# Decoder layer with routed experts: order of the routing work on VectorE and TensorE

### What is the reference?

```python
def moe_ffn(h, w_router, router_bias, w_gate, w_up, w_down):
    t = h.reshape(n_tok, d)                                        # 512 x 1024
    scores = jax.nn.sigmoid((t @ w_router).astype(jnp.float32))    # 64 experts in 8 groups
    sel = scores + router_bias.astype(jnp.float32)
    group_score = jnp.sum(lax.top_k(sel.reshape(n_tok, N_EXPERT_GROUPS, EXPERTS_PER_GROUP), 2)[0], axis=-1)
    best_group = jnp.argmax(group_score, axis=-1)
    in_group = (jnp.arange(N_EXPERTS) // EXPERTS_PER_GROUP)[None, :] == best_group[:, None]
    _, idx = lax.top_k(jnp.where(in_group, sel, MASK_VALUE), TOP_K)        # two experts a token
    wts = jnp.take_along_axis(scores, idx, axis=-1)
    wts = wts / jnp.sum(wts, axis=-1, keepdims=True)
    # tokens sorted by expert into padded blocks, one expert a block
    hid = jax.nn.silu(xb @ w_gate[e]) * (xb @ w_up[e])             # per block
    ys = hid @ w_down[e]
    out = zeros.at[row_tok].add(ys * row_w[:, None])
```

### What was edited?

The sigmoid and the choice of experts are made in two parts: for tiles 0 to 2 and then for tile 3. The group maxima of tiles 0 to 2 stand ahead of VectorE's copy of tile 3's h2T, the rest of their choice behind it. TensorE multiplies the two counts ahead of the ranks, with a semaphore of their own. The number of pairs and the expert of each block are written ahead of the row positions, and the pair weights are computed behind the list of rows.

```diff
@@ TensorE, after the last tile's logits @@
             pe.wait_ge(hot_ready, 1)
+            pe.matmul(bank[5][0:N_EXP, 0:1], hot_sum[:, NT - 1, :], ones[:, 0:1], start=True, stop=True)
+            pe.matmul(bank[4][:, 0:N_EXP], ones[:], hot_sum[:, NT - 1, :], start=True, stop=True).then_inc(counted, 1)
             pe.matmul(bank[3][:, 0:NT * N_EXP], upper_strict[:], both_hot[:].rearrange("p i e -> p (i e)"), start=True, stop=False,
                       skip_group_check=True)
             pe.matmul(bank[3][:, N_EXP:NT * N_EXP], ones[:], hot_sum[:, 0:NT - 1, :].rearrange("p i e -> p (i e)"), start=False, stop=True,
-                      skip_group_check=True)
-            pe.matmul(bank[4][:, 0:N_EXP], ones[:], hot_sum[:, NT - 1, :], start=True, stop=True)
-            pe.matmul(bank[5][0:N_EXP, 0:1], hot_sum[:, NT - 1, :], ones[:, 0:1], start=True, stop=True).then_inc(ranked, 1)
+                      skip_group_check=True).then_inc(ranked, 1)
             pe.wait_ge(nbc_ready, 1)
             ...
@@ ScalarE @@
+            def score(tiles):
+                act.wait_ge(routed, tiles.stop)
+                act.activation(scores[:, tiles, :], bank[2][:, N_EXP * tiles.start:N_EXP * tiles.stop].rearrange("p (i e) -> p i e", e=N_EXP),
+                               ACT.Sigmoid).then_inc(scored, 1)
             sum_squares(3)
+            score(slice(0, NT - 1))
             h2T_out(3)
-            act.wait_ge(routed, NT)
-            act.activation(scores, bank[2][:, 0:NT * N_EXP].rearrange("p (i e) -> p i e", i=NT), ACT.Sigmoid).then_inc(scored, 1)
+            score(slice(NT - 1, NT))
@@ VectorE @@
             norm_tile(3)
+            def group_scores(tiles):
+                dve.wait_ge(scored, 1 if tiles.start == 0 else 2)
+                n, own = tiles.stop - tiles.start, range(tiles.start, tiles.stop)
+                d(dve.tensor_tensor(sel[:, tiles, :], scores[:, tiles, :], over(bc[:, B_RB:B_RB + N_EXP], n), ALU.add))
+                for i in own:
+                    for g in range(GROUPS):
+                        (d if (i, g) == (own[-1], GROUPS - 1) else d.free)(dve.max(best8[:, GROUPS * i + g, :], sel[:, i, 8 * g:8 * g + 8]))
+            def choose(tiles):
+                ...
+                d(dve.tensor_tensor(grp_score[:, tiles, :], best[:, tiles, :, 0], best[:, tiles, :, 1], ALU.add))
+                for i in own:
+                    last_tile(i)(dve.max(top8[:, i, :], grp_score[:, i, :]))
+                for i in own:
+                    last_tile(i)(dve.max_index(top_i[:, i, :], top8[:, i, :], grp_score[:, i, :]))
+                ...
+                d(dve.tensor_tensor(both_hot[:, tiles, :], hot[0][:, tiles, :], hot[1][:, tiles, :], ALU.add))
+                for i in own:
+                    if i == 0:
+                        d(dve.tensor_copy(hot_sum[:, 0, :], both_hot[:, 0, :]))
+                    else:
+                        d(dve.tensor_tensor(hot_sum[:, i, :], hot_sum[:, i - 1, :], both_hot[:, i, :], ALU.add), hot_ready if i == NT - 1 else None)
+            early, late = slice(0, NT - 1), slice(NT - 1, NT)
+            group_scores(early)
             h2T_out(3)
-            dve.wait_ge(scored, 1)
-            ...
-            for s in range(2):
-                d(dve.tensor_tensor(picked[:], hot[s], scores, ALU.mult))
-                d(dve.tensor_reduce(pair_s[:, :, s], picked[:], AX_X, ALU.add))
-            d(dve.tensor_reduce(pair_z, pair_s, AX_X, ALU.add))
-            d(dve.reciprocal(pair_z, pair_z))
-            d(dve.tensor_tensor(pair_s, pair_s, along(pair_z, 2), ALU.mult))
+            choose(early)
+            group_scores(late)
+            choose(late)
             d(dve.memset(endc[:], 0.0))
-            dve.wait_ge(ranked, 1)
+            dve.wait_ge(counted, 1)
             ...
             d(dve.tensor_tensor_scan(blk_end[:], ones[:, 0:N_EXP], n_blk_e[:], 0.0, ALU.mult, ALU.add))
-            d(dve.tensor_scalar(n_pairs_f[:], blk_end[0:1, N_EXP - 1:N_EXP], 0.5, 0.25, ALU.mult, ALU.add))
-            d(dve.tensor_scalar(n_pairs[:], n_pairs_f[:], ROUND, ROUND, ALU.add, ALU.subtract), plan_ready)
             dve.wait_ge(ends_done, 1)
             d(dve.tensor_copy(endc[:], bank[5][0:N_EXP, 0:1]))
             d(dve.tensor_scalar(ended, iota_blk[0:N_EXP, 0:N_BLK], endc[:, 0:1], None, ALU.is_ge), ended_ready)
+            d(dve.tensor_scalar(n_pairs_f[:], blk_end[0:1, N_EXP - 1:N_EXP], 0.5, 0.25, ALU.mult, ALU.add))
+            d(dve.tensor_scalar(n_pairs[:], n_pairs_f[:], ROUND, ROUND, ALU.add, ALU.subtract), plan_ready)
+            dve.wait_ge(owners_done, 1)
+            d(dve.tensor_scalar(blk_exp[:], bank[4][0:1, 0:N_BLK], float(N_EXP - 1), None, ALU.min), plan_ready)
             ...
+            dve.wait_ge(ranked, 1)
             ranks = bank[3][:, 0:NT * N_EXP].rearrange("p (i e) -> p i e", i=NT)
             d(dve.tensor_tensor(at_row, ranks, over(n_blk_e[:], NT), ALU.add))
             ...
-            dve.wait_ge(owners_done, 1)
-            d(dve.tensor_scalar(blk_exp[:], bank[4][0:1, 0:N_BLK], float(N_EXP - 1), None, ALU.min), plan_ready)
             ...
             d(dve.tensor_scalar(row_list[:, LIST_PAIR:2 * LIST_PAIR], bank[2][:, LIST_PAIR:2 * LIST_PAIR], 2.0 * T, None, ALU.add), list_ready)
+            for s in range(2):
+                d(dve.tensor_tensor(picked[:], hot[s], scores, ALU.mult))
+                d(dve.tensor_reduce(pair_s[:, :, s], picked[:], AX_X, ALU.add))
+            d(dve.tensor_reduce(pair_z, pair_s, AX_X, ALU.add))
+            d(dve.reciprocal(pair_z, pair_z))
+            d(dve.tensor_tensor(pair_s, pair_s, along(pair_z, 2), ALU.mult))
```

More of the change, by code:

```diff
@@ L397, in build @@
         router_loaded, routed, scored = sem("router_loaded"), sem("routed"), sem("scored")
-        hot_ready, ranked, nbc_ready, ends_done, ended_ready, owners_done = (
-            sem("hot_ready"), sem("ranked"), sem("nbc_ready"), sem("ends_done"), sem("ended_ready"), sem("owners_done"))
+        hot_ready, counted, ranked, nbc_ready, ends_done, ended_ready, owners_done = (
+            sem("hot_ready"), sem("counted"), sem("ranked"), sem("nbc_ready"), sem("ends_done"), sem("ended_ready"), sem("owners_done"))
         plan_ready, list_terms, list_added, list_ready = sem("plan_ready"), sem("list_terms"), sem("list_added"), sem("list_ready")
@@ L1630, in _ @@
             norm_tile(3)
-            h2T_out(3)
-            dve.wait_ge(scored, 1)
[L1635 to L1656, removed]
-            for s in range(2):
-                (d if s else d.free)(dve.tensor_tensor(hot[s], over(iota_exp[:], NT), along(top_f[:, :, s], N_EXP), ALU.is_equal))
@@ new lines, in choose @@
+            def choose(tiles):
+                n, own = tiles.stop - tiles.start, range(tiles.start, tiles.stop)
+                last_tile = lambda i: d if i == own[-1] else d.free
+                best = best8[:].rearrange("p (i g) m -> p i g m", i=NT)
+                d(dve.tensor_tensor(grp_score[:, tiles, :], best[:, tiles, :, 0], best[:, tiles, :, 1], ALU.add))
[3 more added lines that the diff above has]
+                    last_tile(i)(dve.max_index(top_i[:, i, :], top8[:, i, :], grp_score[:, i, :]))
+                d(dve.tensor_copy(top_f[:, tiles, :], top_i[:, tiles, :]))
+                d(dve.tensor_tensor(grp_pen[:, tiles, :], over(iota_grp[:], n), along(top_f[:, tiles, 0], GROUPS), ALU.not_equal))
+                d(dve.tensor_scalar(grp_pen[:, tiles, :], grp_pen[:, tiles, :], NEG, None, ALU.mult))
+                groups = sel[:, tiles, :].rearrange("p i (g e) -> p (i g) e", g=GROUPS)
+                d(dve.tensor_tensor(groups, groups, along(grp_pen[:, tiles, :].rearrange("p i g -> p (i g)"), 8), ALU.add))
+                for i in own:
+                    last_tile(i)(dve.max(top8[:, i, :], sel[:, i, :]))
+                for i in own:
+                    last_tile(i)(dve.max_index(top_i[:, i, :], top8[:, i, :], sel[:, i, :]))
+                d(dve.tensor_copy(top_f[:, tiles, :], top_i[:, tiles, :]))
+                for s in range(2):
+                    (d if s else d.free)(dve.tensor_tensor(hot[s][:, tiles, :], over(iota_exp[:], n), along(top_f[:, tiles, s], N_EXP), ALU.is_equal))
+                d(dve.tensor_tensor(both_hot[:, tiles, :], hot[0][:, tiles, :], hot[1][:, tiles, :], ALU.add))
+                for i in own:
+                    if i == 0:
+                        d(dve.tensor_copy(hot_sum[:, 0, :], both_hot[:, 0, :]))
+                    else:
+                        d(dve.tensor_tensor(hot_sum[:, i, :], hot_sum[:, i - 1, :], both_hot[:, i, :], ALU.add), hot_ready if i == NT - 1 else None)
```

### Where does the old version spend its time?

How to read it: one execution, slowest core, us unless ns; L and a number is a source line. 1 busy time by engine, 2 the same in 40 slices (tenths; PEclk the granted TensorE clock), 3 DMA queues, 4 the chain that set the end, 5 groups by cost and what they waited for, 6 DMA issues and landing times.

```text
span 1725.0 us, 14127 instructions
## 1 busy us (share of the span) xinstructions
PE 1462.2 (85%) x5173; PEld 743.3 (43%) x5173; DVE 522.3 (30%) x876; ACT 316.1 (18%) x610; POOL 203.7 (12%) x178
## 2 busy tenths in 40 slices
PE   2998989678579999999999999999965877777772
PEld 2454544333244655544555565645443322323220
DVE  5107444553744665410201023111252101011114
ACT  2003121222144431210302031101110101101011
POOL 2003333330600000000000010000001111111110
PEclk8898899878789999999999999999986999999996
DMA  9014222322022112121121212222007999999984
GB/s 337 30 49 146 72 82 77 112 97 98 0 74 73 37 45 66 49 88 59 49 97 49 85 38 74 77 101 103 31 37 316 417 419 418 417 418 402 408 329 153
DMA packets 91571, 260.19 MB, mean 151 GB/s; under 512 B 10128, under 2 KB 35968, under 8 KB 73856
## 3 DMA queue, kind: packets, MB, share of 16 engines
q1 hardware_dynamic: 83488, 248.88, 37.7%
q0 software_dynamic: 7456, 8.51, 1.4%
q10 hardware_dynamic: 576, 2.10, 0.3%
HBM read 260.98 MB, written 16.30 MB: 161 GB/s over the span
## 4 chain that ended last, share of the span: by engine, by line
PE 67%; DMA 16%; DVE 11%; ACT 3%; SPq 1%; issue 1%; DVEq 0%; POOL 0%; POOLq 0%; ACTq 0%
PE proj_ps L716 16%; DMA w_ring<-in_w_expert_up 15%; PE proj_ps L733 13%; PE proj_ps L713 10%; PE proj_ps L738 6%; PE bank L1034 6%; PE bank L984 3%; PE bank L863 2%; DVE arena L1340 1%; DVE arena L1308 1%; DVE small L1435 1%; PE bank L909 1%; PE bank L830 1%; DVE arena L1436 1%; PE bank L811 1%
## 5 line engine op out<-in xcount | busy, mean ns | idle before, releaser
L716 PE MATMUL proj_ps<-hT,w_ring 128*128 128x512 f32 x736 | 333.4, 614 | 0.3 <-ACT arena L1084 0.3
L733 PE MATMUL proj_ps<-hT,w_ring 128*128 128x512 f32 x512 | 227.3, 597 | 0.9 <-DVE branchT L1588 0.9
L716 PEld LDWEIGHTS proj_ps<-hT,w_ring 128*128 128x128 f32 x736 | 144.2, 198 | 182.1 <-issue 180.9
L713 PE MATMUL proj_ps<-w_ring,hT 128*128 128x512 f32 x448 | 202.2, 611 | 5.4 <-DMA w_ring<-in_w_in 4.1
L713 PEld LDWEIGHTS proj_ps<-w_ring,hT 128*128 128x128 f32 x448 | 102.5, 231 | 103.5 <-issue 82.4
L733 PEld LDWEIGHTS proj_ps<-hT,w_ring 128*128 128x128 f32 x512 | 96.4, 191 | 117.0 <-issue 114.2
L1034 PE MATMUL bank<-w_ring,arena 128*64 128x512 f32 x384 | 95.3, 654 | 27.4 <-DMA w_ring<-in_w_expert_up 26.1
L738 PE MATMUL proj_ps<-branchT,w_ring 128*128 128x512 f32 x256 | 115.1, 592 | 0.0
L1084 ACT ACTIVATE arena<-proj_ps 128x512 f32<-128x512 f32 x70 | 41.5, 592 | 356.8 <-PE proj_ps L716 217.0
L1034 PE MATMUL bank<-hT,arena 128*64 128x512 f32 x176 | 83.3, 629 | 20.9 <-DMA branchT<-in_w_expert_up 20.9
L597 POOL TENSOR_TENSOR w_ring<-w_ring,c_act 128x4096 f32<-128x4096 f32 x7 | 49.3, 7045 | 322.5 <-issue 178.2
(11 more groups left out here) (383 smaller groups left out, 1602.4 us busy)
## 6 DMA issues: line engine op xcount, KB each, us to landing
w_ring<-in_w_in SPq DMA_DIRECT2D x18, 2048.0 KB, 7.7
w_ring<-in_w_expert_gate SPq DMA_DIRECT2D x24, 1024.0 KB, 11.7
w_ring<-in_w_expert_up SPq DMA_DIRECT2D x24, 1024.0 KB, 16.2
arena<-in_w_expert_down SPq DMA_DIRECT2D x24, 1024.0 KB, 18.6
branchT<-in_w_expert_down SPq DMA_DIRECT2D x22, 1024.0 KB, 21.7
w_ring<-in_w_ada SPq DMA_DIRECT2D x9, 2048.0 KB, 12.6
w_ring<-in_w_in SPq DMA_DIRECT2D x16, 1024.0 KB, 5.2
hT<-in_w_expert_gate SPq DMA_DIRECT2D x11, 1024.0 KB, 12.3
```

Source lines behind the costliest of these rows:

```text
L713: mm = pe.matmul(ps[:], tokens_of(hT[:, k, :], TOKEN_MAJOR[name], m), w[:, k, :], start=(k == 0), stop=(k == KD - 1))
L716: mm = pe.matmul(ps[:], w[:, k, P * m:P * m + P], hT[:, k, :], start=(k == 0), stop=(k == KD - 1))
L733: mm = pe.matmul(proj_ps[0][:], g_slot[slot][:, k, c0:c0 + P], hT[:, k, :], start=(k == 0), stop=(k == KD - 1))
```

### How fast was the old version?

| | before |
|---|---|
| median of 3 runs (lowest, highest) | 1730.46 us (1729.44, 1734.14) |
| the profiled execution's own time, its span | 1726.76 us, 1725.0 us |
| PE busy | 1462.2 us (85%) |
| DVE busy | 522.3 us (30%) |
| ACT busy, POOL busy | 316.1 us (18%), 203.7 us (12%) |
| chain that ended last, by engine | PE 67%, DMA 16%, DVE 11%, ACT 3% |
| DMA rate in most 43 us slices after 1293 us | 402 to 419 GB/s |
| mean granted TensorE clock | 0.924 |

### What was expected?

A serial routing stretch up to the first expert weights, then saturated transfers, was taken as the bound. Gains of 3.6, 1.5 and 1.6 us sum to 6.7, less 0.4 is 6.3: 1724.2 us, range 1721.0 to 1728.2.

### Did it help?

The kernel now needs 0.5% less time.

| | before | after |
|---|---|---|
| median (lowest, highest) of 8 runs each, beside each other | 1730.46 us (1726.33, 1734.14) | 1719.96 us (1718.46, 1723.88) |
| ratio after to before, 95% interval | | 0.995 [0.9936, 0.9964] |
| the same comparison made once more (5 runs after, 11 before) | 1729.61 us | 1722.68 us, 0.996 [0.9945, 0.9976] |
| the profiled execution's own time, its span | 1726.76, 1725.0 us | 1721.92, 1720.2 us |
| PE, DVE, ACT busy | 1462.2, 522.3, 316.1 us | 1461.4, 523.2, 315.9 us |

The two medians of the first comparison differ by 10.5 us; the text goes by the ratios and their intervals, which are 8.7 us (6.2 to 11.1) and 6.9 us (4.2 to 9.5) of the time before. No engine does noticeably less; what moved is when the expert weights start.

A forecast was written before the change was run, and what follows sets the result against it.

The forecast's parts named there:

- First term: In the routing on VectorE, choosing experts for tiles 0 to 2 early ends the choice near 1289.3: 3.6 us gained.
- Second term: Between TensorE's start and VectorE's use of the counts, counts first and pair weights last need 1.1 us, not 2.6: 1.5 us gained.
- Third term: From counts to expert numbers, at-row and picks (2.7 us) leave the path, rank matmuls cost about 1 us: 1.6 us gained.
- the 0.4 us taken off for the queue: At pair 2's weight issue, some 3 us of queued work falls to nearly none, so 0.4 us comes off the 6.7 us.
- The strongest way to slower: Earlier weights delay pair 0's gather, the queue runs dry, the split's additions find no idle time: 1732 us; slower chance 0.04.

### Why the prediction came out nearly right, and where it missed

The main cause of the gain is that the expert weights start 6.7 us sooner: from the last tile's h2 to their first issue there are 25.6 us before and 18.9 us after, and the stream behind them keeps its length (352.8 and 353.0 us between its first and last issue). With the weights alone held back to about their old start the gain was gone. The timed gain was 8.7 us (6.2 to 11.1) at first and 6.9 us (4.2 to 9.5) when the comparison was made again. The forecast was 6.3 us, or 1724.2 us.

- **What bounds the kernel there.** It was said that a serial stretch ends with the first issue of weights, and that a saturated stream follows, which moves as a whole. Holding back only the weights by 6.3 us, with the list of rows left early, took the whole gain (1.0004 of the time before, 0.9991 to 1.0016, where the change has 0.995). The DMA share is 1.02 before and 1.03 after at about 420 GB/s. The Trainium skill, "Perfetto Trace Analysis", section "Roofline", says that a core active alone is bounded by its 16 DMA engines, some 435 GB/s together; the trace agrees, with 418 GB/s held over most of the stage.
- **First term, the early choice for tiles 0 to 2: 3.6 us said, 3.51 measured.** Times here count from the store of the last tile's h2, which is issued as soon as VectorE has written it. The copy of the last tile's h2T started 0.49 us later than before (0.4 said). The early choice ended 8.1 us behind the store, as said, and 1.3 us behind the last tile's scores: VectorE, not TensorE, still set the end. With the split alone the kernel took 0.9976 of the time before, 4.1 us less. The operations done twice are not free: the choice in one piece took 9.2 us, in the new pieces 2.1, 5.4 and 4.2 us, but 7.5 of these lie beside TensorE's transposes and matmuls of the last tile or just behind them. An addition takes 0.22 us for 64 columns, 0.36 for 192 and 0.42 for 256, so each narrow repetition costs some 0.16 us that doesn't depend on its width. The Trainium skill, "VectorE: DVE Perf Modes", section "The TRN2 errata", gives (N + 151) / 0.96 ns for an f32 addition of two tensors, checked there at N of 512 and 2048. By it an estimate for the three widths is 0.224, 0.357 and 0.424 us, and this trace agrees.
- **Second term, counts first and pair weights last: 1.5 us said, 1.49 measured** (2.59 us from TensorE's start to the use of the counts before, 1.10 after).
- **Third term, experts ahead of the row positions: 1.6 us said, 1.72 measured** (4.88 and 3.16 us). The step in it that the rank matmuls stand ahead of the block ends and cost about 1 us holds: with them put last the first issue came 0.87 us sooner. The new order alone shortened the stretch by 3.27 us; its time, 0.9992 of the one before with 0.9981 to 1.0004, is too coarse to confirm it.
- **The step that failed is the 0.4 us taken off for the queue.** It was said that the queue holds the 12.6 MB of the first two pairs, that some 3 us of this work were left before the change when pair 2's weights were issued, and that nearly none would be left after it. The sum left out the gathers of rows on the same DMA engines: five are issued ahead of pair 2's weights, and they moved 1.12 MB in either kernel, 2.7 us at 418 GB/s. With them the queue has 13.7 MB to move; when pair 2's weights were issued, 10.89 MB of it had moved before the change and 12.38 MB after, so some 6.7 and 3.2 us of work were left. The queue did not run dry: from 1328 to 1338 us of the changed kernel its share stays between 0.99 and 1.08. When the list of rows was held back by 10 us, pair 2's weights were issued 9.9 us later and the stream grew by 7.3 us, so 2.6 us of the delay were free; undisturbed it grew by 0.2 us. So the traces show nothing to take off, and 6.7 us was the better figure; the times are too coarse to tell it from 6.3.
- **A smaller miss in the same step.** Pair 0 was to come as much sooner as the list of rows, about 4 us. The list came 3.96 us sooner, but pair 2's weights were issued only 3.16 us sooner. The first gather of rows took 8.9 us from its issue to the transposes that wait for it, against 8.0 us before.
- **The strongest way to slower**, a late gather of pair 0 and a queue run dry, is a real mechanism, of which only the first step showed, at 0.9 us. For the queue to run dry, the list must come more than 2 to 3 us later than the changed kernel has it.
- **The range.** The median of 1719.96 us lies 1.0 us under the lower end, 1721.0; by the ratios, 0.995 and 0.996 of 1730.46 us, the time is 1721.8 and 1723.5 us, inside the range. Of the distance between forecast and median 0.4 us is the amount taken off, and the rest is of the size of the scatter: the median of the kernel before was 1730.46, 1727.92 and 1729.61 us in three sets of runs, and in eight traces the store of the last tile's h2, with the same work ahead of it, lies between 1275.8 and 1280.9 us.

What stays open: why the first gather took 0.9 us longer (it was issued 9.9 us behind the first weights instead of 6.9, but no run separates that), and whether the excess of the first timed gain over 6.7 us is anything but scatter.

### What carries over to other kernels?

Where a short serial computation decides what a saturated stream of transfers fetches, look for the one value that the first transfer needs, make that first, and push what only the consumer needs (here row positions and pair weights) behind it; in this kernel the gain was then the time by which the first issue moved. It holds as long as the transfers issued first outlast the wait for the consumer, so add up everything that shares their queue, gathers too, and compare it with the time at which the next transfer is issued. Work that is ready early can fill an idle engine even if it must be done in two narrower pieces, as long as the additional operations lie beside the wait.

### What did the runs show of the hardware?

The granted TensorE clock makes the last pairs' work differ by up to 3 us between executions that do the same. The chain of waits of the changed kernel, with the gate and up matmuls of the last two pairs, and a window around the first of them (busy us by engine, PEclk, DMA share, GB/s):

```profile
1658.14 10.10 PE bank L1034 x32
...
1674.62 6.87 PE bank L1034 x32
```

```profile
1656.95:1666.95 10.00, 8.81 (x28) 2.81 (x30) 0.00 (x0) 0.00 (x0) 2.26 (x3) 0.66 0.96 392
```

The last pair's matmuls in the run with the split alone, and in the kernel before:

```profile
1677.58 8.79 PE bank L1034 x32
```

```profile
1679.18 7.09 PE bank L1034 x32
```

The last pair's 32 matmuls take 7.09 us in the kernel before and 8.79 us with the split alone. Those of the pair ahead of it take 7.09, 8.64 and 10.10 us at a mean granted clock of 1.00, 0.82 and 0.70, in the changed kernel run once more, the kernel before and the changed kernel. The first ran at 2.4 GHz throughout, the other two at a mixture of 1.2 and 2.4 GHz. In all three TensorE had waited 2.8 to 2.9 us for weights just before, so the length of that wait does not tell them apart. This is part of the scatter in which a gain of 1 us can't be timed, while the trace shows it to a tenth.

SyncE needs 2.2 us from the last write of the plan to its first issue of weights, before and after (1294.74 to 1296.95 in the changed kernel), in which it reads the number of pairs and two expert numbers into registers; that stretch is now 12% of the path from the last tile's h2.
